# Experts' order in a mixture-of-experts stage: one denominator for two classes of keys

## The edit

The number of experts in the class over 128 rows and the number in the class of 65 to 128 rows are replaced by the larger of the two before the reciprocal is taken, and the offsets of the three classes go from 0, 1, 2 to 0, -1, 1 (times 1/8192). The i-th expert of the two classes then differ only by the offset, and the middling one has the lower key.

```diff
                     then(dve.tensor_scalar(per_kind, so_far[:, :, EXPERTS - 1], 1.0, None, ALU.max))
+                    tt(per_kind[:, 0:1], per_kind[:, 0:1], per_kind[:, 1:2], ALU.max)
+                    then(dve.tensor_copy(per_kind[:, 1:2], per_kind[:, 0:1]))
                     then(dve.reciprocal(per_kind, per_kind))
                     for k in range(KINDS):
-                        then(dve.scalar_tensor_tensor(so_far[:, k, :], so_far[:, k, :], k / 8192.0 - 0.5, per_kind[:, k:k + 1].to_broadcast([P, EXPERTS]),
+                        then(dve.scalar_tensor_tensor(so_far[:, k, :], so_far[:, k, :], (0, -1, 1)[k] / 8192.0 - 0.5, per_kind[:, k:k + 1].to_broadcast([P, EXPERTS]),
                                                       ALU.add, ALU.mult))
```

## The computation

```python
def hier_moe(h, w_rg, b_rg, w_re, b_re, w_ei, w_eo):   # n = 1152, D = 2048, 32 experts, D_EXPERT = 512
    ...                                                # best group of 8, top 2 inside it
    eid = (g[:, None] * EXPERTS_PER_GROUP + top_i).reshape(-1)
    order = jnp.argsort(eid)
    sizes = jnp.bincount(eid, length=N_EXPERTS).astype(jnp.int32)
    xs = hf[tok_s]
    gu = lax.ragged_dot(xs, w_ei, sizes)
    gate, up = jnp.split(gu, 2, axis=-1)
    ys = lax.ragged_dot(jax.nn.silu(gate) * up, w_eo, sizes)
    y = jnp.zeros_like(hf).at[tok_s].add(ys * w_s[:, None].astype(ys.dtype))
```

## Where the time went without the edit

| | |
|---|---|
| time, median of 3 runs | 3495.39 us (3494.32 to 3495.6) |
| profiled execution: its own time | 3501.31 us |
| profiled execution: span | 3499.6 us |
| TensorE busy in the span | 3175.5 us (91%) |
| VectorE, ScalarE, GpSimd busy | 1237.1, 967.5, 1035.3 us |
| HBM read, written | 666.70 MB, 87.43 MB |

### Profiler output for the unedited kernel

One profiled execution on the slowest core, in us unless ns is written; L12 is line 12 of the kernel. 1 busy time (PEld: TensorE's weight loads), 2 busy tenths in 40 slices (PEclk: granted clock), 3 DMA queues, 4 the chain that ended last, 5 costly groups with the idle time before them and its releaser, 6 DMA issues. The chain is left out here.

```text
span 3499.6 us, 49019 instructions
## 1 busy us (share of the span) xinstructions
PE 3175.5 (91%) x17509; PEld 2563.4 (73%) x17510; DVE 1237.1 (35%) x1745; ACT 967.5 (28%) x1330; POOL 1035.3 (30%) x797
## 2 busy tenths in 40 slices
PE   8999999999999998988999948889989899898970
PEld 8999999999999975667887835646557565464740
DVE  3322222100111135883112253425254444343457
ACT  4000000000000024771101124445454545354452
POOL 3444444444444310224445533111111111111110
PEclk9999999999999999999999968999999999999995
DMA  4112111222222284215435537899797989979798
GB/s 154 55 55 69 55 55 55 69 67 65 89 84 67 81 305 149 73 43 189 155 118 168 161 151 259 318 348 377 276 398 275 392 308 343 393 283 385 289 371 360
DMA packets 312562, 691.92 MB, mean 198 GB/s; under 512 B 26599, under 2 KB 155191, under 8 KB 269746
## 3 DMA queue, kind: packets, MB, share of 16 engines
q1 hardware_dynamic: 259892, 587.84, 46.3%
q10 hardware_dynamic: 36011, 64.05, 4.9%
q0 software_dynamic: 16576, 38.90, 3.2%
HBM read 666.70 MB, written 87.43 MB: 215 GB/s over the span
## 5 line engine op out<-in xcount | busy, mean ns | idle before, releaser
L295 PE MATMUL p_z<-hT_hi,p_w_hi 128*128 128x384 f32 x2256 | 756.1, 335 | 2.4 <-DVE p_xs L432 2.4
L297 PE MATMUL p_z<-hT_hi,p_w_lo 128*128 128x384 f32 x2256 | 754.3, 334 | 0.0
L296 PE MATMUL p_z<-hT_lo,p_w_hi 128*128 128x384 f32 x2256 | 754.3, 334 | 0.0
L2220 DVE TENSOR_TENSOR e_w_lo<-expert_raw,e_w_hi 128x2048 fp32r<-128x2048 f32 x160 | 365.5, 2293 | 199.1 <-ACT e_w_hi L2088 198.1
L295 PEld LDWEIGHTS p_z<-hT_hi,p_w_hi 128*128 128x128 f32 x2256 | 424.0, 188 | 2.7 <-DVE p_xs L432 2.7
L296 PEld LDWEIGHTS p_z<-hT_lo,p_w_hi 128*128 128x128 f32 x2256 | 424.1, 188 | 0.0
L297 PEld LDWEIGHTS p_z<-hT_hi,p_w_lo 128*128 128x128 f32 x2256 | 423.9, 188 | 0.0
L277 POOL TENSOR_TENSOR p_w_raw<-p_w_raw,gain 128x1024 f32<-128x1024 f32 x96 | 182.3, 1899 | 671.9 <-issue 332.5
L2088 ACT ACTIVATE e_w_hi<-expert_raw 128x2048 fp32r<-128x2048 f32 x160 | 306.4, 1916 | 243.8 <-PE e_gu L1930 129.5
L1754 POOL COPY e_gather_idx<-e_table 128x2 int32 (+1 forms) x33 | 10.2, 310 | 831.7 <-PE e_t L1861 634.4
L283 POOL TENSOR_TENSOR p_w_lo<-p_w_raw,p_w_hi 128x1024 fp32r<-128x1024 f32 x96 | 237.7, 2476 | 7.7
(11 more groups left out here) (386 smaller groups left out, 4963.4 us busy)
## 6 DMA issues: line engine op xcount, KB each, us to landing
expert_raw<-w_ei SPq DMA_DIRECT2D x256, 1024.0 KB, 10.1
expert_raw<-w_eo SPq DMA_DIRECT2D x128, 1024.0 KB, 11.5
p_w_raw<-w_in SPq DMA_DIRECT2D x96, 512.0 KB, 4.0
m_w_raw<-w_out SPq DMA_DIRECT2D x64, 512.0 KB, 4.4
d_k<-cache_k SPq DMA_DIRECT2D x8, 2048.0 KB, 14.4
d_v<-cache_v SPq DMA_DIRECT2D x8, 2048.0 KB, 10.0
rows_back<-expert_rows SPq DMA_DIRECT2D x12, 1024.0 KB, 16.2
n_x<-x SPq DMA_DIRECT2D x9, 1024.0 KB, 5.3
```

Of the source, the lines that this page charges most:

```text
L295: pe.matmul(out, w_hi[:, k, :], x_hi[:, xk, cols], start=(k == 0), stop=False)
L296: pe.matmul(out, w_hi[:, k, :], x_lo[:, xk, cols], start=False, stop=False)
L297: mm = pe.matmul(out, w_lo[:, k, :], x_hi[:, xk, cols], start=False, stop=(k == KT - 1))
L2220: dve.tensor_tensor(w_lo[:, s, :], raw[:, r, :], w_hi[:, s, :], ALU.subtract).then_inc(lo_done[r], 1)
```

## Expected

The expert stage was taken to be bound by weight traffic plus DMA idle time in six pairs. About -5 us for removed changes of kind, +7 us for the first pair and under 1 us for new operations gave about +3: 3498 us, range 3482 to 3510.

## On the chip

Change in run time: +1.3%.

The changed kernel took 3541.83 us (median of 4 runs, 3538.11 to 3547.25) against 3495.49 us before: a ratio of 1.0127, 95% interval 1.0114 to 1.0139, or some 46 us slower. The profiled execution spans 3538.0 us against 3499.6 us, and its own time was 3539.67 us.

What follows compares the result with a forecast made beforehand.

Steps and rivals of the forecast that it cites:

- What bounds the stage: Expert stage, about 2130 to 3400 us: its end is set by weight traffic plus the DMA's idle time in six pairs.
- the buffers should be as empty ahead of a pair as before: no gain there.: Ahead of pairs: a middling group feeds TensorE at about the DMA's own pace, so no change in DMA idle time.
- About -5 us for the removed changes of kind: Five or six changes from middling to small and small to pair go, each losing at most 1 us of DMA time.
- About +7 us for the early first pair: First pair follows the first middling group after one small group, not two; the DMA idles some 7 us more.
- The way to faster: Changes of kind delay buffer release; six removed pairs of waits give back up to 25 us: 3478 us; chance of faster 0.28.

## Review

### Why the prediction was wrong

The prediction gave 3498 us, some 3 us more than before; the kernel took 3541.83 us, 46 us more. The main cause of the 46 us is that a middling group (65 to 128 rows, one tile) directly ahead of a pair (two tiles) lets the weight loads run ahead until the ring of six raw buffers is full, just before the one kind of group that cannot use the lead. The DMA then stands for about 34 us of a 210 us cycle, from one pair to the next, instead of 22 us of 201 us; in the expert stage it stands 182 us instead of 139 us, and the stage has to find those bytes later.

- **What bounds the stage: right.** The prediction said that the end is set by the weight traffic plus the DMA's idle time in the six pairs. The extra idle time of 43 us, part of it at the end of the middling group ahead of the pair, accounts for the loss of 46 us. With the weight bytes halved the two orders differ by only 9 us (3420.71 and 3429.68 us), so some 37 of the 46 us hang on the weight bytes.
- **The step that failed: "the buffers should be as empty ahead of a pair as before: no gain there."** The prediction set the extra idle time ahead of a pair at nothing; it measured some 9 us for each of the five pairs that now stand behind a middling group. The step was drawn from 10 us in the middle of a middling group, where TensorE and the DMA both run full (10.00 of 10 us, share 1.02). That is the pace of its first products only. From the group's Silu to the copies with which the pair begins there are another 19.5 us (2591.15 to 2610.66) of transposes and output products, in which the DMA fills the ring while TensorE is full from 2595 us on; in the 10 us from there the DMA's share is down to 0.55 and 0.41. The first four units of the pair are then split without waiting for the DMA, and the fifth waits 10.56 us for TensorE, against 5.75 us behind a small group. A small group behind the middling one would have used that lead up: it reads its weights faster than the DMA brings them (two small groups in a row are 31.1 us apart from Silu to Silu with whole loads, 27.4 us with half the bytes), and ahead of a pair in the old order the splits waited for the DMA. The window that the prediction lacked is the end of the middling group, which was on the trace of the kernel before (a share of 0.92 at 2780 to 2790) and was booked by the prediction as time to be saved.
- **That adjacency is the cause** was shown by orders that change nothing else: with one small group put between each middling group and its pair, in the otherwise changed order, the kernel took 3498.36 us, 0.9994 of the time of the kernel before run beside it (0.9984 to 1.0004). With the old keys and only the middling groups moved ahead of the pairs it took 3550.53 us, 1.0145. With the middling group directly behind the pair, three small groups still in a row, it took 3508.38 us, 1.0022.
- **About -5 us for the removed changes of kind:** the middling group and the pair now meet without a small group between them, but a gain of that size cannot be told apart in a cycle that grew from 201 to 210 us.
- **About +7 us for the early first pair:** not borne out. The prediction took it that the DMA would idle 7 us more at a first pair that comes after one small group instead of two. Up to the first small group behind that pair the DMA stands 23 us in either order (0.14 of 167 us, 0.17 of 133 us), and the order with one small group between keeps the first pair as early and comes out level with the time before.
- **The way to faster** (waits at the changes of kind given back, up to 25 us; six pairs of 2.9 and 2.2 us would be 30.6 us, five 25.5 us) did not come: TensorE's waits for copies and for low-part splits grew, from 23.4 and 17.9 us to 28.8 and 27.4 us over the stage.

The Trainium skill's page "Perfetto Trace Analysis" advises, in its section "Optimization Strategy", that where the most-contended engine changes over time, interleaving those regimes may help. The runs agree, with a measure for how finely: the order that lets a small group follow every middling group runs at 3498 us, the one that sets middling groups directly ahead of pairs at 3542 us.

What stays open: why a middling group behind a pair costs only some 8 us in all, though the DMA stands there too (shares of 0.59 and 0.68); whether the 9 us left with half the bytes are more than the spread of those runs; and whether TensorE's lower granted clock (0.96 over the stage, 0.98 before) made part of the 46 us by itself or only came with its longer waits. The order with one small group between ran at 0.97 without a loss.

### What to carry to other kernels

A load-ahead ring is a small store of time. A group of work that runs slower than its loads fills the store, and that is only worth something if a group that runs faster than its loads comes next; so ahead of the slowest kind of group put a fast one. It matters which of two slow groups comes first: here the middling one ahead of the pair cost some 9 us a place, the pair ahead of the middling one under 2 us (8 us in five places). And before calling two groups equal in pace, look at the whole group by windows, its end above all: the mean or the middle of a group hides when it lets the loads run ahead.

### What the runs showed of the hardware

GB/s divided by the DMA share is 382 over the stage of the kernel before (340 at 0.89), 383 in the changed kernel (329 at 0.86), and 382 to 384 in the three other orders, so the mix of neighbours changed when the DMA stood and not how fast it ran. With half the bytes in each transfer the stage ran at 195 to 197 GB/s and a share of 0.59, so 331 to 334 by the same division, less than with whole loads. TensorE was then busy 1127.80 of 1180 us in the old order:

```profile
2140.00:3320.00 1180.00, 1127.80 (x5142) 711.42 (x5142) 513.62 (x566) 599.59 (x571) 161.19 (x165) 0.98 0.59 197
```
